# Encoder block on one core: modulation products on TensorE, x first in the load queue, two w_in slabs multiplied together

## The chip, the core and the metric

The kernel runs on one core of a Trainium2 chip. A core has five engines that run side by side and wait for each other through semaphores: TensorE (PE in the profile, with its weight loads as PEld), VectorE (DVE), ScalarE (ACT), GpSimd (POOL) and SyncE (SP), which here only issues transfers. Data lies in SBUF, 128 partitions wide; TensorE writes its results to PSUM. The metric is the device time of one execution in microseconds (us), the median of several runs.

## The reference, cut to what matters

One encoder block for 1024 tokens of width 1024, all in float32. The part that the change touches is the beginning:

```python
mod = jax.nn.silu(c) @ w_ada[l] + b_ada[l]                  # c: (1, 1024), w_ada: (1024, 6 * 1024)
sh1, sc1, gt1, sh2, sc2, gt2 = jnp.split(mod[:, None, :], 6, axis=-1)
h = rmsnorm(x, g_norm1[l]) * (1.0 + sc1) + sh1              # x: (1, 1024, 1024)
x = x + gt1 * mixer_sublayer(h, w_in[l], ...)               # z = h @ w_in, w_in: (1024, 7168); convolutions; merge; w_o
h = rmsnorm(x, g_norm2[l]) * (1.0 + sc2) + sh2
x = x + gt2 * hier_moe(h, ...)                              # top-1 group, top-2 experts, SwiGLU
return rmsnorm(x, g_final)
```

`sh1` and `sc1`, the first 2048 columns of `w_ada`, are needed before the first product with `w_in` can start. The other four parts of `mod` are needed much later.

## The kernel before

Every engine has a program of its own, written out by hand; what sets the order is the order of the instructions on each engine and the semaphores between them. There is no planner.

**Start.** SP issues eight small loads of parameter rows into `prow` (line 395) and then, for each of eight row tiles i, the tile of x into `xn` (line 397) and the two 128x1024 tiles of `w_ada` for rows i*128 and on, columns of sh1 and sc1, into the four buffers of `stream` (`load_tile`, line 351). A tile goes into a buffer only when VectorE has released it (`st_free`). TensorE transposes the parameter rows (line 1492), VectorE copies them to `cols` and puts silu(c) in their column `ROW_C`.

**Turn i of eight.** ScalarE squares and sums a row tile (line 700), takes a root (693), and scales the tile by 1/rms (703); VectorE refines the root (`rms`, lines 977 to 983), copies the transposed tile i-1 from PSUM to `xnT` (`xT_evac`, 987), and adds the two `w_ada` tiles, each times silu(c) of its 128 rows, to `macc1` (lines 998 and 1000). TensorE transposes the scaled tile (line 1499, eight 128x128 pieces).

**Modulation.** After turn 7 TensorE multiplies the 16 pieces of `macc1`, each loaded as the stationary operand, with one column of ones (line 1505), which sums over the partitions and leaves sh1 and sc1 as columns in PSUM (`s_modc`). VectorE adds the biases (1009) and forms `a1` (1011).

**h and its split.** Float32 products are made as three products of rounded halves: `three` (lines 1483 to 1485) multiplies hi by hi, hi by lo and lo by hi. For each of eight k, h is formed twice: ScalarE writes its rounded half `A_hi` (line 719), VectorE (even k, line 1021) or GpSimd (odd k, line 552) the full value `hsc`, and VectorE subtracts (`A_lo`, line 1030). A slab of `w_in` (1024 rows, 128 columns) is loaded into `w_raw`, cast to `w_hi` (line 711) and subtracted to `w_lo` (970).

**Slabs.** `channel` runs eight times over seven kinds of slab. A slab product is 8 k x 2 halves x 3 = 48 products of 128x512. The first one waits for each k of `A_lo`. After that come output products, routing and the experts, which the change leaves as they are.

Of the kernel before, what the change touches and what calls it, by code (L numbers as in the profile page):

```python
# [72 lines left out]
def encoder_block(nc, x, c, w_ada, b_ada, g_norm1, w_in, conv_a, w_a_out, conv_b, b_conv_b, ln_g, ln_b,  # L73
# [17 lines left out]
    with ExitStack() as ctx:  # L91
# [3 lines left out]
        def at(name, offset, shape, dtype):  # L95
            return nc.alloc_sbuf_tensor_at(name, shape, dtype, offset=base + offset)
# [17 lines left out]
        macc1 = at("macc1", oBl + T4, [P, 2, D], F32)  # L114
        hsc = at("hsc", oBl + 6 * T4, [P, 2, S], F32)
        junk0 = at("junk0", oBl + 5 * T4, [P, D], F32)
# [153 lines left out]
        def sem(name):  # L270
            return ctx.enter_context(nc.semaphore(name))
# [12 lines left out]
        s_macc, s_modc, s_h, s_hhi, s_hlo = sem("macc1_ready"), sem("modc_ps"), sem("h_f32"), sem("h_hi"), sem("h_lo")  # L284
# [67 lines left out]

        def wait_tile(eng, m):
            eng.wait_ge(st_full[m % 4], 16 * (m // 4 + 1))
# [32 lines left out]
        def _(sp):  # L387
# [5 lines left out]
            for src, r, n in ((conv_b, 0, KB), (conv_a, ROW_CONV_A, KA), (b_conv_b, ROW_BIAS_B, 1), (ln_g, ROW_LN_G, 1),  # L393
                              (ln_b, ROW_LN_B, 1), (g_norm1, ROW_G1, 1), (b_ada[0:2], ROW_SH, 2), (c, ROW_C, 1)):
                sp.dma_start(prow[r:r + n, :], src).then_inc(s_par, 16)
            for i in range(NT):
                sp.dma_start(xn[:, i, :], x[i * P:(i + 1) * P, :]).then_inc(x_full[i], 16)
                for q in range(2):
                    load_tile(sp, M_ADA1 + 2 * i + q, w_ada[i * P:(i + 1) * P, q * D:(q + 1) * D])
# [4 lines left out]
            sp.wait_ge(s_cols, 2)  # L404
            with sp.Fori(0, KT) as ch:
                for kind in range(NK):
                    s = W_SLOT[kind]

                    held(w_lo_done, ch * NK + (kind - W_BACK[kind] + 1 + CREDIT_SLAB))
                    sp.dma_start(raw3[:, s], slab_in(KINDS[kind], ch)).then_inc(wr_full[s], 16)  # L410
                    if kind in (0, 2, 4, 5):
                        q = (0, 2, 4, 5).index(kind)
                        held(st_free[q], ch + M_ADA2 // 4)
                        sp.dma_start(stream[:, q, :], w_ada[bass.ds(ch * P, P), (2 + q) * D:(3 + q) * D]).then_inc(st_full[q], 16)

# [108 lines left out]
        def _(pool):  # L524
# [164 lines left out]
        def _(act):  # L689
# [5 lines left out]

            act.wait_ge(s_cols, 1)
            a.activation(sig_c[:], cols[:, :, ROW_C], ACT.Sigmoid).then_inc(s_sigc, 1)
            for i in range(NT):
                act.wait_ge(x_full[i], 16)
                a.activation(junk0[:], xn[:, i, :], ACT.Square, accum_out=ss[:, i:i + 1]).then_inc(s_ssq, 1)  # L700
                take_root(0, i)
                act.wait_ge(s_rstd, i + 1)
                a.activation(xn[:, i, :], xn[:, i, :], ACT.Copy, scale=rstd[:, i:i + 1]).then_inc(s_xn, 1)
# [10 lines left out]
            for kind in range(2):  # L714
                split(kind, W_SLOT[kind], 16, CREDIT_SLAB)
# [4 lines left out]
            def channel(ch, last):  # L720
                for kind in range(NK):
# [19 lines left out]
                    if name in ("gate_a", "gate_b"):  # L741
# [6 lines left out]
                    split(None, s, ch * (16 * W_PER_ROUND[s]) + 16 * (over * W_PER_ROUND[s] + W_TURN[k2] + 1),  # L748
                          ch * NK + (kind + 2 - W_BACK[k2] + 1 + CREDIT_SLAB))

            with act.Fori(0, KT - 1) as ch:
                channel(ch, False)
# [187 lines left out]
        def _(dve):  # L940
# [47 lines left out]

            for i in range(NT):
                dve.wait_ge(s_ssq, i + 1)  # L990
                rms(0, i).then_inc(s_rstd, 1)
                if i >= 1:
                    xT_evac(i - 1)
                for q in range(2):
                    m = M_ADA1 + 2 * i + q
                    wait_tile(dve, m)
                    if i == 0:
                        ins = v.tensor_scalar(macc1[:, q, :], tile(m), cols[:, i, ROW_C:ROW_C + 1], None, ALU.mult)
                    else:
                        ins = v.scalar_tensor_tensor(macc1[:, q, :], tile(m), cols[:, i, ROW_C:ROW_C + 1], macc1[:, q, :],  # L1000
                                                     ALU.mult, ALU.add)
# [22 lines left out]
            for k in range(KT):  # L1024
                if k % 2 == 0:
                    dve.wait_ge(s_h, k // 2 + 1)
                else:
                    dve.wait_ge(s_hp, k // 2 + 1)
                dve.wait_ge(s_hhi, k + 1)
                v.tensor_tensor(A_lo[:, k, :], hsc[:, k % 2, :], A_hi[:, k, :].bitcast(F32), ALU.subtract).then_inc(s_hlo, 1)  # L1030
                if k % 2 == 0 and k + 2 < KT:
                    h_even(k + 2)
            dve.wait_ge(s_rows_in, 16)
# [4 lines left out]
            def channel(ch, last):  # L1038
# [8 lines left out]
                for kind in range(NK):  # L1047
# [26 lines left out]
                    if not (last and kind == NK - 1):  # L1074
                        split(W_SLOT[k2], ch * NK + (kind + 3))
                    if kind in (0, 2, 4, 6):
                        q = kind // 2
                        dve.wait_ge(st_full[q], ch * 16 + 16 * (M_ADA2 // 4 + 1))
# [24 lines left out]
            with dve.Fori(0, KT - 1) as ch:  # L1103
                channel(ch, False)
# [373 lines left out]
        def _(pe):  # L1478
# [11 lines left out]
            pe.wait_ge(s_par, 16 * 8)  # L1490
# [3 lines left out]
            for i in range(NT):  # L1494
# [34 lines left out]
            def channel(ch, last):  # L1529
                for kind in range(NK):  # L1530
# [3 lines left out]
                    slab_product(W_SLOT[kind], ps[:, PS_SLOT[kind], :], s_hlo if kind == 0 else None,  # L1534
                                 s_lastk if last and kind == NK - 1 else None).then_inc(pe_slab, 1)

            with pe.Fori(0, KT - 1) as ch:
                channel(ch, False)
# [288 lines left out]
```

## Time and profile before

| | |
|---|---|
| median of 3 runs | 1692.61 us (1691.16 to 1692.96) |
| the profiled execution | 1691.49 us, its span 1689.8 us |
| PE busy | 1584.6 us (94%) |
| DVE busy | 1360.3 us (81%) |
| ACT, POOL busy | 695.4 us (41%), 365.5 us (22%) |
| modulation columns complete in PSUM | 63.6 us from the span's start |
| first product with w_in | 67.4 us |

Times in the trace are counted from the start of the span. The share of busy time says little on its own: the question for this change is at what time TensorE starts its long unbroken run of slab products, and what it waited for until then. PEclk is the granted clock as a share of full speed, 1.00 for 2.4 GHz and 0.50 for 1.2 GHz; the record of it begins with its first change, at about 71.5 us, so up to there the column prints 1.00 whatever the clock was, and the pace of the products has to be read instead.

### The profile page before, as it was taken

The numbers are of one execution on the slowest core, as the hardware profiler recorded it, in microseconds if no ns is written. First come the engines' busy times: TensorE is split into PE (matmuls) and PEld (weight loads), VectorE is DVE, ScalarE is ACT, GpSimd is POOL, SyncE is SP. The second block draws the span as 40 slices with busy tenths as digits, with TensorE's granted clock in tenths as the row PEclk, the third lists the DMA queues.
The fourth block names the chain that finished last, engine by engine and source line by source line (L and its number), as shares of the span: only waits on it lengthen the run. The fifth ranks groups of instructions, "written<-read, shape, count | busy, mean of one in ns | idle before, by whom it ended". The sixth has DMA issues, their size and how long they took to land.

```text
span 1689.8 us, 21438 instructions
## 1 busy us (share of the span) xinstructions
PE 1584.6 (94%) x7093; PEld 1291.7 (76%) x7093; DVE 1360.3 (81%) x1151; ACT 695.4 (41%) x584; POOL 365.5 (22%) x217
## 2 busy tenths in 40 slices
PE   2699999999999999999999988999999999999985
PEld 2588888888888888778878856888887777777774
DVE  5777878697878877988465467999999989989996
ACT  3411011211112012346131135777777666666773
POOL 1101000000000010000000011455454544445451
PEclk9999999999999999999999969999999999999997
DMA  7414233232314233535453248999999999999964
GB/s 251 151 63 137 63 111 105 73 120 87 112 62 137 58 116 114 179 118 187 140 174 138 87 175 310 367 364 372 377 357 351 355 359 358 356 351 359 371 198 163
DMA packets 167196, 351.83 MB, mean 208 GB/s; under 512 B 16907, under 2 KB 90659, under 8 KB 167158
## 3 DMA queue, kind: packets, MB, share of 16 engines
q1 hardware_dynamic: 150888, 309.73, 51.6%
q0 software_dynamic: 16272, 41.62, 8.1%
q8 instruction: 22, 0.36, 0.1%
q14 instruction: 14, 0.11, 0.0%
HBM read 323.32 MB, written 45.62 MB: 218 GB/s over the span
## 4 chain that ended last, share of the span: by engine, by line
PE 61%; DMA 16%; DVE 12%; issue 5%; ACT 3%; POOL 1%; DVEq 0%; SPq 0%; POOLq 0%; ACTq 0%
PE ps L1483 19%; PE ps L1485 19%; PE ps L1484 19%; DMA e_raw<-in_w_down_dram 12%; DMA xg<-d_h,g_idx 3%; DVE e_lo L1368 2%; DVE e_lo L1364 2%; ACT e_hi L854 2%; DVE conv_acc_b L1094 1%; DVE macc L1000 1%; PE ps L1703 1%; POOL g_idx L626 1%; PE ps L1636 1%; DVE B_lo L1179 1%; DMA prow<-in_c_dram 1%
## 5 line engine op out<-in xcount | busy, mean ns | idle before, releaser
L1483 PE MATMUL ps<-A_hi,w_hi 128*128 128x512 f32 x1024 | 400.7, 391 | 4.7 <-DVE A_lo L1030 4.7
L1485 PE MATMUL ps<-A_hi,w_lo 128*128 128x512 f32 x1024 | 399.3, 390 | 0.0
L1484 PE MATMUL ps<-A_lo,w_hi 128*128 128x512 f32 x1024 | 399.3, 390 | 0.0
L1364 DVE TENSOR_TENSOR e_lo<-e_raw,e_hi 128x2048 fp32r<-128x2048 f32 x136 | 309.1, 2286 | 11.5 <-ACT e_hi L848 9.9
L1094 DVE SCALAR_TENSOR_TENSOR conv_acc_b<-glu,colc,conv_acc_b 128x1024 f32<-128x1024 f32 x232 | 298.0, 1284 | 10.2 <-DVE rows L1079 0.5
L848 ACT CAST e_hi<-e_raw 128x2048 fp32r<-128x2048 f32 x136 | 259.7, 1913 | 61.3 <-PE ps L1485 56.6
L1483 PEld LDWEIGHTS ps<-A_hi,w_hi 128*128 128x128 f32 x1024 | 192.8, 188 | 46.0 <-issue 4.4
L1484 PEld LDWEIGHTS ps<-A_lo,w_hi 128*128 128x128 f32 x1024 | 192.8, 188 | 40.4 <-issue 0.5
L1485 PEld LDWEIGHTS ps<-A_hi,w_lo 128*128 128x128 f32 x1024 | 192.7, 188 | 40.2
L1483 PE MATMUL ps<-e_hi,xT_hi 128*128 128x512 f32 x528 | 212.5, 403 | 0.0
L1485 PE MATMUL ps<-e_hi,xT_lo 128*128 128x512 f32 x528 | 207.0, 392 | 0.0
L1484 PE MATMUL ps<-e_lo,xT_hi 128*128 128x512 f32 x528 | 206.3, 391 | 0.0
L1368 DVE TENSOR_TENSOR e_lo<-e_raw,e_hi 128x2048 fp32r<-128x2048 f32 x66 | 150.7, 2285 | 28.4 <-ACT e_hi L854 28.4
L854 ACT CAST e_hi<-e_raw 128x2048 fp32r<-128x2048 f32 x66 | 126.0, 1911 | 92.2 <-DMA e_raw<-in_w_down_dram 67.7
L632 POOL DMA_INDIRECT d_x<-y_sb,s_idx x31 | 86.4, 2786 | 297.2 <-DVE y_sb L1389 286.1
L970 DVE TENSOR_TENSOR w_lo<-w_raw,w_hi 128x1024 fp32r<-128x1024 f32 x72 | 87.9, 1222 | 63.9 <-ACT w_hi L711 60.4
L711 ACT CAST w_hi<-w_raw 128x1024 fp32r<-128x1024 f32 x72 | 73.6, 1047 | 156.8 <-PE ps L1485 154.0
L1483 PE MATMUL ps<-e_hi,hT_hi 128*128 128x512 f32 x264 | 106.6, 404 | 10.5 <-DVE hT_lo L1383 10.4
L1485 PEld LDWEIGHTS ps<-e_hi,xT_lo 128*128 128x128 f32 x528 | 99.4, 188 | 21.7
L1483 PEld LDWEIGHTS ps<-e_hi,xT_hi 128*128 128x128 f32 x528 | 100.1, 190 | 18.6
L1484 PEld LDWEIGHTS ps<-e_lo,xT_hi 128*128 128x128 f32 x528 | 99.7, 189 | 18.9
L1484 PE MATMUL ps<-e_lo,hT_hi 128*128 128x512 f32 x264 | 105.1, 398 | 0.0
(286 smaller groups left out, 2113.6 us busy)
## 6 DMA issues: line engine op xcount, KB each, us to landing
e_raw<-in_w_gate_dram SPq DMA_DIRECT2D x132, 512.0 KB, 6.0
e_raw<-in_w_up_dram SPq DMA_DIRECT2D x132, 512.0 KB, 12.5
e_raw<-in_w_down_dram SPq DMA_DIRECT2D x66, 1024.0 KB, 14.0
w_raw<-in_w_in_dram SPq DMA_DIRECT2D x56, 512.0 KB, 4.2
stream<-in_w_ada_dram SPq DMA_DIRECT2D x48, 512.0 KB, 5.6
xn<-in_x_dram SPq DMA_DIRECT2D x8, 512.0 KB, 6.5
d_short<-conv_acc_a POOLq DMA_DIRECT2D x8, 512.0 KB, 4.0
d_gate_a<-gate_st POOLq DMA_DIRECT2D x8, 512.0 KB, 2.9
```

Source lines behind the costliest of these rows:

```text
L626: g.tensor_copy(g_idx[:, slot:slot + 1], idx_all[:, bass.ds(blk, 1)]).then_inc(p_copy, 1)
L632: g.indirect_dma_start(d_x1, bass.IndirectOffsetOnAxis(ap=idx_ap, axis=0), rows_ap, None, bounds_check=S - 1, oob_is_err=False, compute_op ...
L711: a.copy(w_hi[:, slot, :], w_raw[:, slot, :]).then_inc(w_hi_done, 1)
L848: a.copy(e_hi[:, q, :], e_raw[:, q, :]).then_inc(gu_hi, 1)
L854: a.copy(e_hi[:, 4 + q, :], e_raw[:, 4 + q, :]).then_inc(d_hi, 1)
L970: v.tensor_tensor(w_lo[:, slot, :], w_raw[:, slot, :], w_hi[:, slot, :].bitcast(F32), ALU.subtract).then_inc(w_lo_done, 1)
L1094: lstep(v.scalar_tensor_tensor(conv_acc_b[:], glu[:, t:t + S], w, conv_acc_b[:], ALU.mult, ALU.add))
L1364: v.tensor_tensor(e_lo[:, q, :], e_raw[:, q, :], e_hi[:, q, :].bitcast(F32), ALU.subtract).then_inc(gu_lo, 1)
L1368: v.tensor_tensor(e_lo[:, 4 + q, :], e_raw[:, 4 + q, :], e_hi[:, 4 + q, :].bitcast(F32), ALU.subtract).then_inc(d_lo, 1)
L1483: t.matmul(dst, st_hi, mv_hi, start=first, stop=False)
L1484: t.matmul(dst, st_hi, mv_lo, start=False, stop=False)
L1485: return t.matmul(dst, st_lo, mv_hi, start=False, stop=last)
```

## The change

- SP's queue now begins with x. The tiles of `w_ada` for sh1 and sc1 have places of their own (`ada_a` in the space of `A_hi`, `ada_b`, and the four buffers of `stream` for k = 6 and 7), so none of their loads waits for a release. The first three slabs of `w_in` are loaded in the same run. The small parameter loads go to ScalarE's queue, with `conv_b` in two pieces (30 rows and 1).
- VectorE no longer touches these `w_ada` tiles; `macc1` is gone. TensorE multiplies each 128x128 piece of each tile, as the stationary operand, with the silu(c) column of its rows: 8 k x 2 x 8 pieces, 128 products with one column, each into a PSUM column of its own. VectorE sums the eight k with one TENSOR_REDUCE. The products of k = 0, 1 and 2 stand between the transposes of x, the others behind them.
- ScalarE squares two tiles ahead; VectorE computes mean squares two tiles ahead.
- ScalarE instead of GpSimd writes `hsc` for odd k.
- Slabs 0 and 1 are multiplied together, k by k: 12 products for each k. Slab 2 is split ahead of the first channel. The first turn of `channel` stands outside the loop on each engine.

The diff, cut to its core:

```diff
+        ADA_GROUP = [(0, 1, 2), (3, 4, 5), (6,), (7,)]
+        ADA_IN = [32 * len(ks) for ks in ADA_GROUP]
...
-            for i in range(NT):
+            for i in range(2):
+                load_x(i)
+            load_ada(0)
+            for i in range(2, 4):
+                load_x(i)
+            load_ada(1)
+            for i in range(4, 6):
+                load_x(i)
+            load_ada(2)
+            for i in range(6, NT):
+                load_x(i)
+                load_ada(i - 3)
+            load_ada(5)
+            for kind in range(2):
+                load_in(kind)
+            for k in range(6, KT):
+                load_ada(k)
+            load_in(2)
...
-            pool.wait_ge(s_a1, 1)
-            for k in range(1, KT, 2):
-                if k >= 3:
-                    pool.wait_ge(s_hlo, k - 1)
-                g.tensor_scalar(hsc[:, 1, :], xnT[:, k, :], a1[:, k:k + 1], modc[:, 0, k:k + 1], ALU.mult, ALU.add).then_inc(s_hp, 1)
...
             for k in range(KT):
                 a.activation(A_hi[:, k, :], xnT[:, k, :], ACT.Identity, scale=a1[:, k:k + 1], bias=modc[:, 0, k:k + 1]).then_inc(s_hhi, 1)
+                if k % 2 == 1:
+                    if k >= 3:
+                        act.wait_ge(s_hlo, k - 1)
+                    a.activation(hsc[:, 1, :], xnT[:, k, :], ACT.Identity, scale=a1[:, k:k + 1], bias=modc[:, 0, k:k + 1]).then_inc(s_hp, 1)
...
+            for i in range(2):
+                x_mean_square(i)
             for i in range(NT):
-                dve.wait_ge(s_ssq, i + 1)
-                rms(0, i).then_inc(s_rstd, 1)
+                x_rstd(i)
+                if i + 2 < NT:
+                    x_mean_square(i + 2)
                 if i >= 1:
                     xT_evac(i - 1)
-                for q in range(2):
-                    m = M_ADA1 + 2 * i + q
-                    wait_tile(dve, m)
...
-                    step(ins)
-                    dve.sem_inc(st_free[m % 4], 1)
-            dve.sem_inc(s_macc, 1)
...
             dve.wait_ge(s_modc, 1)
-            step(v.tensor_tensor(modc[:], ps[:, 3, 0:2 * KT].rearrange("p (q k) -> p q k", q=2),
-                                 cols[:, :, ROW_SH:ROW_SC + 1].rearrange("p k q -> p q k"), ALU.add))
+            dve.sem_inc(st_free[3], 1)
+            step(v.tensor_reduce(modc[:].rearrange("p q k -> p (q k)"), ps[:, 3, 0:2 * KT * KT].rearrange("p (i j) -> p j i", i=KT), AX_X, ALU.add))
+            step(v.tensor_tensor(modc[:], modc[:], cols[:, :, ROW_SH:ROW_SC + 1].rearrange("p k q -> p q k"), ALU.add))
...
-            pe.wait_ge(s_macc, 1)
-            pe.wait_ge(s_const, 1)
-            for q in range(2):
-                for k in range(KT):
-                    last = t.matmul(ps[:, 3, q * KT + k:q * KT + k + 1], macc1[:, q, k * P:(k + 1) * P], ones[:, 0:1], start=True, stop=True)
-            last.then_inc(s_modc, 1)
+            def modulation(k):
+
+                g = [k in ks for ks in ADA_GROUP].index(True)
+                pe.wait_ge(st_full[g], ADA_IN[g])
+                for q in range(2):
+                    for j in range(KT):
+                        n = (k * 2 + q) * KT + j
+                        last = t.matmul(ps[:, 3, n:n + 1], ada(k, q)[:, j * P:(j + 1) * P], cols[:, k, ROW_C:ROW_C + 1], start=True, stop=True)
...
+            for i in range(3):
+                x_transpose(i)
+            pe.wait_ge(s_cols, 2)
+            for k in range(3):
+                modulation(k)
+                x_transpose(3 + k)
+            for i in range(6, NT):
+                x_transpose(i)
+            for k in range(3, KT):
+                modulation(k)
...
+            def two_slabs():
+
+                for k in range(KT):
+                    pe.wait_ge(s_hlo, k + 1)
+                    for kind in range(2):
+                        for h in range(2):
...
```

Two places show what moved. The first is TensorE from its start to the first slab product. `prow` are the parameter rows, `xn` the scaled tiles of x, `macc_58` the sums of VectorE, `ada_a`, `ada_b` and `stream` the tiles of `w_ada`. Before:

```order
L1492 MATMUL ps<-ident,prow 128x41 x8
L1499 MATMUL ps<-ident,xn 128x128 x64
L1505 MATMUL ps<-ones,macc_58 128x1 x16
L1537 UNCONDITIONAL_BRANCH
L1537 ISA
```

And after the change:

```order
L1553 MATMUL ps<-ident,prow 128x41 x8
L1560 MATMUL ps<-ident,xn 128x128 x24
L1570 MATMUL ps<-cols,ada_a 128x1 x16
L1560 MATMUL ps<-ident,xn 128x128 x8
L1570 MATMUL ps<-cols,ada_a 128x1 x16
L1560 MATMUL ps<-ident,xn 128x128 x8
L1570 MATMUL ps<-cols,ada_a 128x1 x16
L1560 MATMUL ps<-ident,xn 128x128 x24
L1570 MATMUL ps<-cols,ada_a 128x1 x16
L1570 MATMUL ps<-cols,ada_b 128x1 x32
L1570 MATMUL ps<-cols,stream 128x1 x32
```

The 16 products with one column have become 128, of which 48 stand between transposes and 80 behind the last one.

The second place is VectorE in the turns over x, from the root of one tile to that of the next. Before:

```order
L983 TENSOR_TENSOR rstd<-rstd,newton 128x1
L987 COPY xnT<-ps 128x8x128
L1000 SCALAR_TENSOR_TENSOR macc_58<-stream,cols,macc_58 128x1024 x2
L977 TENSOR_SCALAR msq<-ss 128x1
L980 RECIPROCAL rstd<-root 128x1
```

And after, for the last two tiles and the modulation columns:

```order
L1037 COPY xnT<-ps 128x8x128
L1050 RECIPROCAL rstd<-root 128x1
L1051 SCALAR_TENSOR_TENSOR newton<-rstd,msq 128x1
L1052 TENSOR_SCALAR newton<-newton 128x1
L1053 TENSOR_TENSOR rstd<-rstd,newton 128x1
L1037 COPY xnT<-ps 128x8x128 x2
L1020 TENSOR_TENSOR w_lo<-w_raw,w_hi 128x1024 x2
L1068 TENSOR_REDUCE modc<-ps 128x16
L1069 TENSOR_TENSOR modc<-modc,cols 128x16
```

The two wide products with `stream` are gone from each turn; the copy of transposed tile i-1 still stands behind the root of tile i and ahead of that of tile i+1.

## Rows read from the trace of the kernel before

**Rows 1.** Stretches: busy time (and instructions) of each engine, PEclk, DMA share, GB/s.

```profile
20.00:30.00 10.00, 4.55 (x19) 3.35 (x17) 8.77 (x15) 4.63 (x8) 0.00 (x0) 1.00 0.86 295
...
100.00:200.00 100.00, 100.00 (x443) 82.83 (x442) 80.06 (x65) 15.00 (x15) 4.31 (x4) 1.00 0.28 89
...
4.00:14.00 10.00, 1.04 (x8) 0.93 (x8) 0.50 (x1) 0.27 (x2) 1.48 (x1) 1.00 0.94 342
```

**Rows 2.** Timeline, one turn over x: start, us, engine, line, operation, [idle before <-releaser].

```profile
41.09 0.20 ACT L693 ACTIVATE root<-msq 128x1 f32<-128x1 f32 x1 [2.30 <-DVE msq L977]
...
42.12 1.22 DVE L987 COPY xnT<-ps 128x1024 f32<-128x1024 f32 x1
42.24 1.15 ACT L703 ACTIVATE xn<-xn,rstd 128x1024 f32<-128x1024 f32 x1 [0.94 <-DVE rstd L983]
43.26 2.71 DVE L1000 SCALAR_TENSOR_TENSOR macc<-stream,cols,macc 128x1024 f32<-128x1024 f32 x2
43.29 1.04 ACT L700 ACTIVATE junk<-xn 128x1024 f32<-128x1024 f32 x1
43.44 1.97 PE L1499 MATMUL ps<-ident,xn 128*128 128x128 f32 x8 [3.67 <-ACT xn L703]
```

**Rows 3.** Chain that ended last, from turn 7 on: start, us, what.

```profile
55.09 1.30 DVE macc L1000
...
56.58 7.00 PE ps L1505 x32
63.61 0.19 DVE modc L1009
63.82 0.18 DVE a L1011
```

**Rows 4.** Line 1505, weight load and product: ns min/median/max, first and last start.

```profile
L1505 PEld LDWEIGHTS ps<-ones,macc x32: 288/333/338, 56.6 to 63.1; 128*128 128x128 f32 x32
L1505 PE MATMUL ps<-ones,macc x32: 352/352/373, 56.6 to 63.2; 128*128 128x1 f32 x32
```

**Rows 5.** Timeline of h and the first slab products.

```profile
64.35 1.63 DVE L1021 TENSOR_SCALAR hsc<-xnT,a,modc 128x1024 f32<-128x1024 f32 x1
66.02 1.23 DVE L1030 TENSOR_TENSOR A_lo<-hsc,A_hi 128x1024 fp32r<-128x1024 f32 x1
67.28 0.81 DVE L1021 TENSOR_SCALAR hsc<-xnT,a,modc 128x1024 f32<-128x1024 f32 x1
...
67.39 0.77 PE L1483 MATMUL ps<-A_hi,w_hi 128*128 128x512 f32 x1 [3.82 <-DVE A_lo L1030]
67.95 0.63 PE L1484 MATMUL ps<-A_lo,w_hi 128*128 128x512 f32 x1
...
70.94 0.63 PE L1485 MATMUL ps<-A_hi,w_lo 128*128 128x512 f32 x1
...
72.26 0.39 PE L1483 MATMUL ps<-A_hi,w_hi 128*128 128x512 f32 x1
...
80.51 0.51 PE L1483 MATMUL ps<-A_hi,w_hi 128*128 128x512 f32 x1 [0.41 <-DVE A_lo L1030]
```

**Rows 6.** Timeline of TensorE late in the kernel, router products (line 1636) and transposes (1620).

```profile
960.73 1.07 PE L1620 MATMUL ps<-ident,stream 128*128 128x128 f32 x8
...
972.55 1.87 PE L1636 MATMUL ps<-w_r,s 128*128 128x36 f32 x16
974.26 2.25 PE L1620 MATMUL ps<-ident,stream 128*128 128x128 f32 x16
```

**Rows 7.** Stretches around that place; columns as in rows 1.

```profile
976.40:979.60 3.20, 3.20 (x28) 3.08 (x27) 1.08 (x6) 3.18 (x5) 0.00 (x0) 1.00 1.02 292
979.80:982.40 2.60, 1.00 (x5) 0.86 (x5) 2.53 (x5) 0.00 (x0) 0.19 (x1) 0.50 0.99 354
```

**Rows 8.** Timeline of the parameters and the first tile.

```profile
12.11 1.04 PE L1492 MATMUL ps<-ident,prow 41*128 41x41 f32 x8 [12.11 <-DMA prow<-in_c_dram]
...
15.00 1.28 ACT L693 ACT_TABLE_LOAD   x1
```

More of the change, by code:

```diff
@@ L713, in _ @@
             act.wait_ge(s_cols, 2)
-            for kind in range(2):
+            for kind in range(3):
                 split(kind, W_SLOT[kind], 16, CREDIT_SLAB)
@@ L719, in _, with channel @@
                 a.activation(A_hi[:, k, :], xnT[:, k, :], ACT.Identity, scale=a1[:, k:k + 1], bias=modc[:, 0, k:k + 1]).then_inc(s_hhi, 1)
-            def channel(ch, last):
+                if k % 2 == 1:
+                    if k >= 3:
+                        act.wait_ge(s_hlo, k - 1)
+                    a.activation(hsc[:, 1, :], xnT[:, k, :], ACT.Identity, scale=a1[:, k:k + 1], bias=modc[:, 0, k:k + 1]).then_inc(s_hp, 1)
+            def channel(ch, last, first=False):
                 for kind in range(NK):
@@ L747, in channel @@
                     s = W_SLOT[k2]
-                    split(None, s, ch * (16 * W_PER_ROUND[s]) + 16 * (over * W_PER_ROUND[s] + W_TURN[k2] + 1),
-                          ch * NK + (kind + 2 - W_BACK[k2] + 1 + CREDIT_SLAB))
-            with act.Fori(0, KT - 1) as ch:
+                    if not (first and kind == 0):
+                        split(None, s, ch * (16 * W_PER_ROUND[s]) + 16 * (over * W_PER_ROUND[s] + W_TURN[k2] + 1),
+                              ch * NK + (kind + 2 - W_BACK[k2] + 1 + CREDIT_SLAB))
+            channel(0, False, True)
+            with act.Fori(1, KT - 1) as ch:
                 channel(ch, False)
@@ L1032, in _ @@
                     h_even(k + 2)
+            split(W_SLOT[2], 3)
             dve.wait_ge(s_rows_in, 16)
@@ L1037, in _, with channel @@
             N_STEPS = 1 + 4 + KB - 1 + KA
-            def channel(ch, last):
+            def channel(ch, last, first=False):
                 count = [0]
@@ L1073, in channel @@
                     k2 = (kind + 2) % NK
-                    if not (last and kind == NK - 1):
+                    if not (last and kind == NK - 1) and not (first and kind == 0):
                         split(W_SLOT[k2], ch * NK + (kind + 3))
@@ L1101, in channel @@
                 assert count[0] == N_STEPS, count
-            with dve.Fori(0, KT - 1) as ch:
+            channel(0, False, True)
+            with dve.Fori(1, KT - 1) as ch:
                 channel(ch, False)
@@ L1489, in _ @@
             pe.wait_ge(s_fill, 2)
-            pe.wait_ge(s_par, 16 * 8)
+            pe.wait_ge(s_par, 16 * 9)
             for k in range(KT):
@@ L1493, in _, with x_transpose @@
             last.then_inc(s_parT, 1)
-            for i in range(NT):
+            def x_transpose(i):
                 pe.wait_ge(s_xn, i + 1)
@@ L1528, in _, with channel @@
                 6: (act_evac, 4, CREDIT_ACT_EVAC + 2)}
-            def channel(ch, last):
+            def two_slabs():
[3 more added lines that the diff above has]
+                        for h in range(2):
+                            cols_h = slice(h * H, (h + 1) * H)
+                            last = three(ps[:, PS_SLOT[kind], cols_h], w_hi[:, W_SLOT[kind], k * P:(k + 1) * P], w_lo[:, W_SLOT[kind], k * P:(k + 1) * P],
+                                         A_hi[:, k, cols_h], A_lo[:, k, cols_h], k == 0, k == KT - 1)
+                        if k == KT - 1:
+                            last.then_inc(pe_slab, 1)
+            def channel(ch, last, first=False):
                 for kind in range(NK):
@@ L1533, in channel @@
                     pe.wait_ge(w_lo_done, ch * NK + (kind + 1 + CREDIT_SLAB))
-                    slab_product(W_SLOT[kind], ps[:, PS_SLOT[kind], :], s_hlo if kind == 0 else None,
+                    if first and kind == 0:
+                        continue
+                    if first and kind == 1:
+                        two_slabs()
+                        continue
+                    slab_product(W_SLOT[kind], ps[:, PS_SLOT[kind], :], None,
                                  s_lastk if last and kind == NK - 1 else None).then_inc(pe_slab, 1)
-            with pe.Fori(0, KT - 1) as ch:
+            channel(0, False, True)
+            with pe.Fori(1, KT - 1) as ch:
                 channel(ch, False)
```

74 lines of the change are left out of this document (54 added, 20 removed).

## Prediction

> **What bounds the kernel now.** I read four views in this order. The stretches come first: from 100 us on TensorE is busy for 100.00 of 100.00 us [rows 1], so the start is worth exactly the time by which that unbroken run begins earlier or later; in the start VectorE is the busy one, 8.77 of 10 us, and TensorE has 4.55. The timeline of one turn over x shows why: a copy of 1.22, two products with w_ada of 2.71 together, the small steps of the root between them, while TensorE's eight transposes take 1.97 and wait 3.67 for ScalarE's scaled tile [rows 2]. The chain then shows what ends the start: VectorE's last product at 55.09, TensorE's products with a column of ones at 56.58 for 7.00 us, and two short VectorE steps at 63.61 and 63.82 [rows 3]. So the modulation columns are complete at 63.6 us. Last comes the path from there to the first slab product at 67.39 [rows 5]: VectorE's h for k = 0 (1.63 us), its A_lo (1.23), then TensorE, at first slowly.
>
> **What one product with one column costs.** This number decides the case. Line 1505 is the same kind of product as the new ones: a 128x128 float32 piece loaded as the stationary operand, one moving column. The program has 16 of them, the trace 32, each with a weight load of its own [rows 4], so a float32 product is two passes. They stand without a pause from 56.58 and take 7.00 us [rows 3], 0.219 us a pass and 0.4375 us a product. The loads last 333 ns in the median and at most 338, overlapping one another [rows 4]; so the load of the weights sets the pace, not the one column.
>
> Is that TensorE's lower clock, and would a longer run raise it? The slab products right behind show the two levels by their pace: from 67.95 to 70.94 seven starts in 2.99 us, 0.427 us each [rows 5], and in the long run 443 in 100 us, 0.226 each [rows 1]; the change comes between, at about 71.5 us, some 4.1 us after the 512-column products began. So the start ran at 1.2 GHz, and 7.00 us of one-column products ahead of it did not raise the clock. The other direction speaks alike: late in the kernel TensorE runs only 36-column products and transposes from 972.55 on [rows 6], is busy for all of 976.40 to 979.60 at a granted clock of 1.00, and has 0.50 right behind [rows 7]. It had not been idle when the clock fell. At the higher level a pass with 36 columns takes 1.87 us / 16 = 0.117 us, and eight transposes take 1.07 [rows 6] where they take 1.97 at the lower one [rows 2].
>
> [...]
>
> **The change, part by part.**
>
> Removed: VectorE's products with w_ada, 2.71 us in each of eight turns [rows 2], the pacing of the loads by them, and the 16 products of 7.00 us.
>
> Added on TensorE: 8 k x 2 x 8 = 128 products, 256 passes, 256 x 0.219 = 56.0 us, 7.0 for each k. That is what VectorE did beside the loads, now done eight times over, since the sum over k no longer comes ahead of the weight loads. Nothing hides it but the wait for x: the first slab product needs all of it.
>
> When can it begin? Two things are needed, and they come together. The third transpose: tiles 0 and 1 of x (1 MB at the 342 GB/s of the first loads [rows 1], after some 3 us) and their squares (1.04 and the read of the sum, about 1.2 each [rows 2]) end at about 8.5; then two tables at 1.28 [rows 8], sigmoid, root, the square of tile 2 and the scaling at 1.15 bring tile 0 to about 14.3; each further tile takes a root, a square and a scaling, 0.20 + 1.2 + 1.15 and gaps, 2.7 us; tile 2 at 19.7, its transposes to 21.7. The w_ada tiles of the first group: they end with the twelfth load, 6.3 MB, 18.4 us at 342 GB/s or 21.3 at 295 [rows 1], behind 1 to 3 us of issue. I take 22 for the first product. Late end: the parameters land no earlier than today, 12.11 [rows 8], which moves the chain to 25 or 26. Early end: 20.
>
> From there TensorE goes in its fixed order: three k of 7.0 with a set of transposes behind each, two more sets, five k: 56.0 + 5 x 1.97 = 65.9 us. One new wait stands in it. VectorE copies transposed tile i-1 ahead of the root of tile i+1, and the sets 3 to 5 now stand behind products, so VectorE waits there with the roots of tiles 5 to 7 queued behind, and ScalarE's scaling behind those. For tile 7 it shows: after set 5 come a copy (1.22), the root (0.94) and the scaling (1.15), 3.3 us, of which set 6 covers 1.97 [rows 2]; TensorE waits 1.4. Sum: 22 + 65.9 + 1.4 = 89.3 us, against 63.6. The end of the modulation moves by **+25.7 us**.
>
> Behind it the change gives something back. GpSimd no longer works beside VectorE: h for k = 0 takes 0.81 instead of 1.63 [rows 5], and a reduction of 128 numbers comes in, about 0.3: -0.5. The first two slabs: before, the first has 4.1 us at the slow pace and waits for A_lo up to k = 7, at 80.51; six products end it at 81.9, the second, 48 x 0.226 = 10.9, at 92.8, 25.4 us after 67.39. Together they are 96 products, 12 for each k; in 4.1 us at 0.427 TensorE does 9.6 of them, the other 86.4 take 19.5, in all 23.6, with A_lo always ahead (ScalarE's three passes of 1.15 for two k are 3.5 us beside TensorE's 24 x 0.226 = 5.4; without that cover a pair would cost 2 us less or more). -1.8, together **-2.3 us**.
>
> At nothing: x first in the queue (its tiles are early, but TensorE stands behind the products), the split of slab 2 ahead of the channel (before, it lay beside the first two slabs), the turn outside the loop, and SP's wait for the buffers of stream, which the products of k = 6 release at about 80 us with the load of slab 3 queued behind; slab 3 is needed some 45 us later.
>
> **The sum.** +25.7 - 2.3 = +23.4 us on the profiled execution's 1691.5 (span 1689.8 and 1.7 around it): 1714.9. That execution lies 1.1 below the median of the runs, so the forecast for the median is **1716**.
>
> **The rivals.**
>
> *The higher clock comes (faster).* If TensorE goes to 2.4 GHz with the first modulation products, 256 x 0.117 = 30.0, five sets of transposes 5.4, and 1.4 make 36.8 us; complete at 58.8, -4.8; with the 2.3 and about 2 more, if the clock lasts into the slabs, -9, 1684. It decides below 0.127 us a pass: there 256 passes cost 32.5, and the modulation is late by just the 2.3 that come back. For it: the new run is much longer than 7 us. Against it: rows 4, and the fall in rows 7 under wider products than these. 0.05.
>
> *The higher clock comes in the middle.* Half the passes at each level: 43 instead of 56 us, 1703; earlier, down to no change. 0.05, of which 0.02 within the noise.
>
> *The start is later.* Parameters or the first group of w_ada only at 26: 1720. It is a part of the forecast's case, a chance of 0.15.
>
> *The change does not bring TensorE's work behind the loads, but beside them.* If nothing ever waited, TensorE would still have 56.0 + 8 x 1.97 = 71.8 us of its own from about 12: 84, 1711. That is the lower end while the pace is 0.219. 0.1, also within the case.
>
> **How the numbers follow.** Slower at the lower clock, with all its starts: 0.90, from 1710 to 1722 by the ends above and 1 or 2 us in either direction for the moment at which the clock rises in the slabs. The range goes 1708 to 1722. A measurement of this kernel tells some 0.2%, 3.4 us, from no change: faster 0.05, same 0.02, slower 0.93.
>
> **What would show it.** In the new trace, the 256 passes with one column at 0.219 us each, 7.0 us for each k and no idle time between the last five; the modulation columns at about 89 us (87 to 93); the first transposes' end at about 22; a wait of about 1.4 us on ScalarE's tile 7; from the first slab product 23.6 us to the 96th; and nothing else moved after that. The forecast is wrong if the passes come at 0.12 us, or if the products begin well ahead of 20 or behind 26 us.

## The result and the profile after

The changed kernel takes 1712.76 us (median of 4 runs, 1711.47 to 1718.05) against 1692.78 beside it (4 runs, 1691.16 to 1694.01): 1.0124 times as long, 95% interval 1.0101 to 1.0148. 1716 had been predicted, 1708 to 1722. The profiled execution took 1711.47, its span is 1709.8, 20.0 more than that of before. The head of its page (busy us, share of the span, instructions):

```profile
span 1709.8 us, 21770 instructions
...
PE 1628.5 (95%) x7317; PEld 1337.4 (78%) x7317; DVE 1338.9 (78%) x1136; ACT 693.1 (41%) x583; POOL 362.2 (21%) x213
```

TensorE is busy 43.9 us more and the kernel is 20 us longer; VectorE is busy 21.4 us less, and that buys nothing. Where the time lies is seen in the start, in the timeline of TensorE (start, us, line, operation, idle time before and its releaser), to be held against [rows 3, 5]:

```profile
21.07 1.09 PE L1560 MATMUL ps<-ident,xn 128*128 128x128 f32 x8 [1.03 <-ACT xn L747]
22.00 5.39 PE L1570 MATMUL ps<-cols,ada_a 128*128 128x1 f32 x32
...
49.26 1.09 PE L1560 MATMUL ps<-ident,xn 128*128 128x128 f32 x8 [1.59 <-ACT xn L747]
50.19 6.20 PE L1570 MATMUL ps<-cols,ada_a 128*128 128x1 f32 x32
56.25 13.79 PE L1570 MATMUL ps<-cols,ada_b 128*128 128x1 f32 x64
69.91 13.79 PE L1570 MATMUL ps<-cols,stream 128*128 128x1 f32 x64
87.37 0.77 PE L1544 MATMUL ps<-A_hi,w_hi 128*128 128x512 f32 x1 [3.67 <-DVE A_lo L1089]
...
111.31 0.39 PE L1544 MATMUL ps<-A_hi,w_hi 128*128 128x512 f32 x1
```

The products with w_ada run from 22.00 to 69.91 + 13.79 = 83.70 with one wait of 1.59 us; before, the modulation columns stood at 63.6. The last row is the 97th slab product, the first behind slabs 0 and 1. The same product of before, in its timeline:

```profile
92.92 0.39 PE L1483 MATMUL ps<-A_hi,w_hi 128*128 128x512 f32 x1
```

So 20.1 us stand at the end of the modulation, 20.0 at the first slab product (87.37 against 67.39) and 18.4 at the 97th. The pace shows in the row of line 1570 (product with `ada_b`: ns min/median/max, first and last start):

```profile
L1570 PE MATMUL ps<-cols,ada_b x64: 352/352/352, 56.3 to 69.7; 128*128 128x1 f32 x64
```

Sixty-three steps from 56.3 to 69.7: 0.213 us a pass. The stretches (length, busy time and count of PE, PEld, DVE, ACT, POOL; granted clock; DMA share; GB/s):

```profile
20.20:23.40 3.20, 2.33 (x22) 2.33 (x22) 2.93 (x8) 3.20 (x7) 0.00 (x0) 1.00 1.02 408
24.00:47.00 23.00, 23.00 (x110) 23.00 (x111) 4.93 (x14) 5.09 (x10) 0.00 (x0) 0.50 0.75 261
47.60:50.80 3.20, 1.61 (x16) 1.54 (x15) 1.90 (x5) 2.74 (x3) 0.29 (x1) 1.00 0.01 3
51.00:83.00 32.00, 32.00 (x152) 32.00 (x151) 2.88 (x3) 1.03 (x2) 0.46 (x1) 0.50 0.23 62
```

TensorE is busy for 32.00 of 32.00 us with these passes, and its clock stays at 1.2 GHz. It was at 2.4 GHz in two short stretches. Each holds a set of transposes and reaches into the first products behind it; the 1.09 for eight transposes confirms the level, against 1.97 at the lower one [rows 2]. Up to the first of them TensorE had run nothing but transposes.

### The profile page after: what moved, and what is told of

It reads as the page before. It is cut to its first block, busy times and chain, and to the rows that moved or that the text cites. A ratio compares the mean times of both kernels' runs of the same rounds, so it can differ in the third digit from the quotient of the medians.

```text
span 1709.8 us, 21770 instructions
## 1 busy us (share of the span) xinstructions
PE 1628.5 (95%) x7317; PEld 1337.4 (78%) x7317; DVE 1338.9 (78%) x1136; ACT 693.1 (41%) x583; POOL 362.2 (21%) x213
## 4 chain that ended last, share of the span: by engine, by line
PE 65%; DMA 17%; DVE 9%; issue 4%; ACT 4%; POOL 1%; DVEq 0%; ACTq 0%; POOLq 0%; SPq 0%
PE ps L1544 19%; PE ps L1546 19%; PE ps L1545 19%; DMA e_raw<-in_w_down_dram 14%; PE ps L1570 3%; DVE e_lo L1429 2%; DMA xg<-d_h,g_idx 2%; ACT e_hi L904 2%; DVE conv_acc_b L1154 1%; DVE e_lo L1425 1%; PE ps L1800 1%; PE ps L1733 1%; POOL g_idx L658 1%; DVE B_lo L1240 1%; ACT e_hi L898 1%
## 5 line engine op out<-in xcount | busy, mean ns | idle before, releaser
L1429 DVE TENSOR_TENSOR e_lo<-e_raw,e_hi 128x2048 fp32r<-128x2048 f32 x66 | 150.8, 2286 | 23.8 <-ACT e_hi L904 23.4
L1546 PEld LDWEIGHTS ps<-e_hi,xT_lo 128*128 128x128 f32 x528 | 99.2, 188 | 21.7
```

The costliest lines, as they stand in the source:

```text
L1429: v.tensor_tensor(e_lo[:, 4 + q, :], e_raw[:, 4 + q, :], e_hi[:, 4 + q, :].bitcast(F32), ALU.subtract).then_inc(d_lo, 1)
L1546: return t.matmul(dst, st_lo, mv_hi, start=False, stop=last)
```

## The experiments

All of them start from the changed kernel. In each comparison the kernel before ran beside it, with a median of 1690 to 1692 us.

### The changed kernel once more

The two short stretches at 2.4 GHz had not been foreseen. This run, without an edit, asks whether they are there each time.

> The changed kernel itself, for more of its runs. Theory A (the time went into 256 weight loads of the one-column products, most of them at 1.2 GHz, where the profiled run of it has one 0.213 us after another; the clock is at 2.4 GHz only for two stretches of 3.4 us behind transposes that stand close together): runs without those two stretches are longer by what they save, some 4 to 6 us, so the runs fall into two groups, about 1711 to 1713 us and about 1718, the latter with the higher mean clock in the list because the record of the clock then starts later. Rival B (the slow single run was a disturbance): one group at 1712 and no tie between time and clock.

Measured: 1715.62 us (median of 4, 1713.24 to 1716.62), 1.0136 times before (1.0119 to 1.0153). In this profile the clock did not rise in the start, by the pace in TensorE's timeline:

```profile
20.63 1.97 PE L1560 MATMUL ps<-ident,xn 128*128 128x128 f32 x8 [1.03 <-ACT xn L747]
22.39 6.82 PE L1570 MATMUL ps<-cols,ada_a 128*128 128x1 f32 x32
...
51.08 1.97 PE L1560 MATMUL ps<-ident,xn 128*128 128x128 f32 x8 [1.50 <-ACT xn L747]
52.84 6.83 PE L1570 MATMUL ps<-cols,ada_a 128*128 128x1 f32 x32
...
73.18 13.79 PE L1570 MATMUL ps<-cols,stream 128*128 128x1 f32 x64
90.64 0.76 PE L1544 MATMUL ps<-A_hi,w_hi 128*128 128x512 f32 x1 [3.67 <-DVE A_lo L1089]
```

The third and the last set of transposes take 1.97 instead of 1.09, the 32 passes behind the third 6.82 instead of 5.39, and the modulation ends at 86.97, 3.3 us later than in the first profile. So the program has two courses in its start. The granted clock of a whole run tells them apart in part, since its record starts with the first change: four runs at 0.960 to 0.963 took 1711.47 to 1715.20 us (mean 1713.1), four at 0.980 to 0.984 took 1713.24 to 1718.05 (mean 1716.0). The 2.9 us between the means fit the 3.3 of the traces, though two runs of the first group and one of the second lie in the other's range. The groups are closer than the 4 to 6 us that had been expected, and only the two profiled executions show the courses themselves.

### Three k fewer

If the passes are what holds the start, leaving out a known number must bring the slabs forward by just their time. The products of k = 3, 4 and 5 are left out and their columns are zero, so three eighths of sh1 and sc1 are missing.

```diff
+            step(v.memset(ps[:, 3, 0:2 * KT * KT], 0.0))
...
-            for k in range(3, KT):
+            for k in range(6, KT):
                 modulation(k)
```

> The changed kernel without the modulation products of k = 3, 4 and 5 (their PSUM columns are zeroed instead, so the modulation lacks three eighths of its sum). Theory A: 48 products, 96 passes at 0.213 us, 20.5 us less: 1692 us. Rival C (the time went into the wait for loads and the chain of ScalarE and VectorE over x, and TensorE's products lie beside it): the products of k = 6 and 7 would still end at about the same time, 1709 to 1713 us.

Measured: 1678.34 us (1674.74 to 1679.64), well below what was expected. The start did as expected:

```profile
66.81 0.77 PE L1545 MATMUL ps<-A_hi,w_hi 128*128 128x512 f32 x1 [3.67 <-DVE A_lo L1090]
```

87.37 - 66.81 = 20.56 us for 96 passes, 0.214 each: no other wait took their place. (Both profiles have the two short rises of the clock.) The rest of the gain is of another kind. With other modulation values the tokens can go to other experts, and the groups of the page show one block of expert work less (this kernel first, the changed kernel below):

```profile
L1545 PE MATMUL ps<-e_hi,xT_hi 128*128 128x512 f32 x512 | 206.4, 403 | 0.0
```

```profile
L1544 PE MATMUL ps<-e_hi,xT_hi 128*128 128x512 f32 x528 | 212.2, 402 | 0.0
```

Sixteen products fewer here and eight in the group with `hT_hi` (256 instead of 264), each in three forms: 72 x 0.226 = 16.3 us, about the 14 that the total has left over. The time of this run therefore measures two things, and only its start is used.

### A wide float32 product behind each eight

Two theories of the low clock: it goes with the one-column products, or it is low here whatever runs. One product with 512 moving columns, float32, stands behind each eight of one column; its result goes unused.

```diff
+                    if not (k == KT - 1 and q == 1):
+                        last = t.matmul(ps[:, 2, 0:H], ident[:], ada(k, q)[:, 0:H], start=True, stop=True)
```

> The changed kernel with one more product behind each eight one-column products but the last: 512 columns, float32, into a PSUM place that nobody reads. Work is only added: 15 products of two passes. Theory A, with the clock as the cause: wide products bring 2.4 GHz, a one-column pass then takes 0.107 to 0.117 us, the 256 take 27 to 30 us instead of 52, the added ones 13, and the time falls to about 1700 to 1703 us. If the clock stays low for all of it: 15 x 2 x 0.85 = 26 us more, 1738. Rival D (the weight load itself sets 0.213 us whatever the clock): the added work at the higher clock only, 1726.

Measured: 1736.01 us (1734.87 to 1736.67), 1.0258 times before (1.0241 to 1.0275). TensorE's stretch from 37.5 on was busy throughout and had 0.50:

```profile
33.90:37.10 3.20, 3.20 (x25) 2.72 (x25) 1.61 (x6) 1.24 (x2) 0.00 (x0) 1.00 1.03 406
37.50:54.00 16.50, 16.50 (x60) 13.19 (x61) 1.83 (x5) 1.24 (x2) 0.00 (x0) 0.50 0.15 44
```

The clock rose three times for about 3 us, and with the wide products among the passes it was at 0.50 for the rest. The 15 of them took 26.8 us of TensorE's time (1.84 each at the lower level), and the modulation ended at 108.5 us, 24.8 later than in the first profile. That is close to the 1738 us expected for a clock that stays low; this run does not tell the two theories apart.

### Six bf16 products behind each eight

The same with much more of it: six products of 512 columns in bf16 behind each eight, 90 in all, all of them work that nothing needs.

```diff
+            g.memset(fill_b[:], 1.0)
...
+                    if not (k == KT - 1 and q == 1):
+                        for f in range(6):
+                            last = t.matmul(ps[:, 2, 0:H], fill_b[:, 0:P], fill_b[:, 0:H], start=True, stop=True)
```

> The changed kernel with six more products behind each eight one-column products but the last, each bf16, 512 columns, one pass, into a PSUM place that nobody reads: 90 added products. The single wide product of two passes did not bring the clock up for good. Theory A: if these do, a pass takes 0.107 us, the 256 take some 28 us, the added ones 90 x 0.22 = 20 us, together 48 against 54: the kernel does more and takes no longer, 1706 to 1712 us. If the clock stays at 1.2 GHz: 90 x 0.43 = 39 us more, 1752. Rival D (the weight load takes 0.213 us at either level): 1732 to 1735 us.

Measured: 1713.38 us (1708.61 to 1717.87), 1.0145 times before (1.0129 to 1.0161). The stretches, and under them rows of TensorE's timeline at either level:

```profile
27.00:50.50 23.50, 21.01 (x163) 17.67 (x166) 8.30 (x19) 6.44 (x8) 0.95 (x1) 1.00 0.59 197
51.00:64.00 13.00, 13.00 (x49) 9.28 (x47) 1.37 (x2) 0.00 (x0) 0.00 (x0) 0.50 0.00 0
65.00:84.00 19.00, 18.85 (x140) 15.28 (x142) 0.00 (x0) 0.00 (x0) 0.00 (x0) 1.00 0.27 80
```

```profile
40.51 1.84 PE L1572 MATMUL ps<-cols,ada_a 128*128 128x1 f32 x16
42.21 1.46 PE L1575 MATMUL ps<-fill_b 128*128 128x512 bf16 x6
...
52.51 3.41 PE L1572 MATMUL ps<-cols,ada_a 128*128 128x1 f32 x16
55.78 2.72 PE L1575 MATMUL ps<-fill_b 128*128 128x512 bf16 x6
```

Now the clock is at 2.4 GHz for most of the start. From the first of 16 passes to the first bf16 product behind them it is 1.70 us at the higher level (40.51 to 42.21), 0.106 a pass, and 3.27 at the lower (52.51 to 55.78), 0.204. That measures the disputed price: the pass follows the clock. And the clock, low under the passes alone, was at 2.4 GHz for most of the time with these products between them. The kernel does 90 products more than the changed one and takes as long, a little more than the 1706 to 1712 us expected. It fell back to 0.50 at about 51 us, behind the wait for tile 7, and stayed there for 13 us with the same work in hand, so the work alone does not decide when it rises.

### The sum on VectorE again, all else changed

If the move of the products to TensorE is the whole loss, undoing that part alone must bring the time below before.

```diff
+                if i >= 2:
+                    add_ada([0, 1, 2][(i - 2) // 2], i % 2)
...
+            for k in [3, 4, 5, 6, 7]:
+                add_ada(k, 0)
+                add_ada(k, 1)
+            dve.sem_inc(s_macc, 1)
...
-            for k in range(3, KT):
-                modulation(k)
+            pe.wait_ge(s_macc, 1)
...
+            for q in range(2):
+                for j in range(KT):
...
+                    last = t.matmul(ps[:, 3, n:n + 1], macc1[q][:, j * P:(j + 1) * P], ones[:, 0:1], start=True, stop=True)
```

> The changed kernel with the sum over k back on VectorE (16 products of 1.3 us from the new places of w_ada, then 16 one-column products on TensorE as in the kernel before); x first, squares ahead, ScalarE's hsc, two slabs together and the third split ahead stay. Theory A: VectorE has 18 us for x and 21 for the products behind 13 us, 52 us; 7 us of one-column products at 1.2 GHz bring the modulation to 59 instead of 63.6 us of the kernel before; with 1.8 us from the two slabs 1686 us, 3 less if the clock is up. Rival C (x first and the other parts cost something of their own): 1693 us or more.

Measured: 1688.03 us (10 runs, 1684.35 to 1692.93), 0.9981 times before (0.9968 to 0.9995). TensorE's timeline:

```profile
53.78 3.58 PE L1585 MATMUL ps<-ones,macc1a 128*128 128x1 f32 x16 [14.96 <-DVEq L1080]
57.22 3.55 PE L1585 MATMUL ps<-ones,macc1b 128*128 128x1 f32 x16
64.01 0.77 PE L1559 MATMUL ps<-A_hi,w_hi 128*128 128x512 f32 x1 [3.23 <-DVE A_lo L1104]
```

The first slab product comes at 64.01, 3.4 us ahead of before. So the loss of the change lies in the 112 added products, and its other parts together are worth a little: 1688.03 against 1691.37 beside it. Of these parts only the two slabs are taken apart, below. TensorE waits 14.96 us for VectorE ahead of the sum: idle time that the next run uses.

### Shared between the two engines

VectorE adds seven of the eight k; TensorE multiplies k = 3 in its wait, 32 passes; VectorE finishes sh1 ahead of sc1, so that half of the last products lie beside its work.

```diff
+            for q in range(2):
+                for k in [4, 5, 6, 7]:
+                    add_ada(k, q)
+                dve.sem_inc(s_macc, 1)
...
+            for k in [3]:
                 modulation(k)
...
+            for q in range(2):
+                pe.wait_ge(s_macc, q + 1)
+                for j in range(KT):
...
+                    last = t.matmul(ps[:, 3, n:n + 1], macc1[q][:, j * P:(j + 1) * P], ones[:, 0:1], start=True, stop=True)
```

> The kernel with the sum on VectorE again, but k = 3 left to TensorE's one-column products (16, in the time in which it waits), and VectorE's columns of sh1 finished ahead of those of sc1, so that TensorE sums them over the partitions meanwhile. Theory A: VectorE has two products of 1.3 us less, and 3.5 of the 7 us of TensorE at the end lie beside VectorE: the modulation is complete at 55 us instead of 60.8 (the kernel before 63.6), and the time is 1682 us, some 10 below the kernel before. Rival C (something else in the start holds the first slab product): no faster than the 1688 of the sum on VectorE alone.

Measured: 1680.96 us (5 runs, 1678.55 to 1682.35), 0.9942 times before (0.9928 to 0.9955).

```profile
39.23 6.83 PE L1586 MATMUL ps<-cols,ada_a 128*128 128x1 f32 x32
46.33 3.54 PE L1597 MATMUL ps<-ones,macc1a 128*128 128x1 f32 x16 [0.28 <-DVEq L1080]
51.86 3.57 PE L1597 MATMUL ps<-ones,macc1b 128*128 128x1 f32 x16 [1.99 <-DVEq L1080]
58.91 0.77 PE L1560 MATMUL ps<-A_hi,w_hi 128*128 128x512 f32 x1 [3.47 <-DVE A_lo L1105]
```

The first slab product is at 58.91, 8.5 us ahead of before. The same products on the same engine are free where TensorE waits (the sum of VectorE is still 0.28 us behind them), and cost 0.213 us a pass at 1.2 GHz where it does not.

### Slabs one after the other

How much of the gain in the first two slabs, for which the prediction had 1.8 us, comes from multiplying them together?

```diff
-                    if first and kind == 0:
-                        continue
-                    if first and kind == 1:
-                        two_slabs()
-                        continue
-                    slab_product(W_SLOT[kind], ps[:, PS_SLOT[kind], :], None,
+                    slab_product(W_SLOT[kind], ps[:, PS_SLOT[kind], :], s_hlo if first and kind == 0 else None,
```

> The changed kernel with slabs 0 and 1 one after the other again, as before. Theory A: from the first slab product to the 97th it takes 25 us or more instead of the 23.9 that the changed kernel takes, because the first slab outruns A_lo; the time goes up by 1 to 2 us, which a single run can hardly tell: the trace is to be read.

Measured (one run): 1710.61 us, and in the timeline

```profile
90.52 0.77 PE L1544 MATMUL ps<-A_hi,w_hi 128*128 128x512 f32 x1 [3.67 <-DVE A_lo L1089]
...
102.83 0.50 PE L1544 MATMUL ps<-A_hi,w_hi 128*128 128x512 f32 x1 [0.39 <-DVE A_lo L1089]
...
115.20 0.39 PE L1544 MATMUL ps<-A_hi,w_hi 128*128 128x512 f32 x1
```

115.20 - 90.52 = 24.68 us for 96 products, against 23.94 with the slabs together and 25.53 before. These totals hold the moment at which the clock rises in the slabs as well: with the slabs together they go from 23.6 (a wide float32 product) to 24.6 us (shared) where the slabs begin at 1.2 GHz. What the merge is worth is read from the waits for A_lo. Without it two stand in this trace, ahead of the products at 99.43 and 102.83, and with the slower steps behind them they cost about 1.0 us; the trace with the slabs together has none. So of the 1.6 us that the change gains here, about 1.0 come from the merge and 0.6 stay without it, from an A_lo that is ready earlier. At least 25 us had been expected in all; the clock rose 3.9 us after the first slab product here, 4.5 in the first profile, which is worth 0.2 us.

### All transposes ahead of the products

Does the order of the change, with products between the transposes and its wait for tile 7, cost something?

```diff
-            for i in range(3):
+            for i in range(NT):
                 x_transpose(i)
             pe.wait_ge(s_cols, 2)
-            for k in range(3):
-                modulation(k)
-                x_transpose(3 + k)
-            for i in range(6, NT):
-                x_transpose(i)
-            for k in range(3, KT):
+            for k in range(KT):
                 modulation(k)
```

> The changed kernel with all eight sets of transposes ahead of all modulation products. Theory A: the last set ends at about 36 us (VectorE and ScalarE no longer wait for sets behind products), 128 products at 0.427 us follow without a pause, 54.6 us, the modulation is complete at 91 us instead of 84 to 87: 1717 to 1719 us. Rival C (the interleaving, with VectorE's wait for sets 3 to 5, is what costs): earlier than 84 us and under 1711.

Measured (one run): 1718.84 us; the modulation ends at 90.4:

```profile
34.05 1.96 PE L1560 MATMUL ps<-ident,xn 128*128 128x128 f32 x8 [1.51 <-ACT xn L747]
35.79 27.30 PE L1570 MATMUL ps<-cols,ada_a 128*128 128x1 f32 x128
...
76.61 13.79 PE L1570 MATMUL ps<-cols,stream 128*128 128x1 f32 x64
94.07 0.77 PE L1544 MATMUL ps<-A_hi,w_hi 128*128 128x512 f32 x1 [3.67 <-DVE A_lo L1089]
```

54.6 us of products in one run, from 35.79 to 90.4, at the low pace to the end: a longer run of these products did not bring the higher clock here, and the order of the change is worth 3.4 us over this one (86.97 in its profile without a rise).

### Shared, with bf16 products in TensorE's waits

The two findings together: the shared sum, and bf16 products that nothing needs in the places where TensorE would wait for VectorE.

```diff
             for i in range(NT):
                 x_transpose(i)
+                fill_b16(3)
...
+                fill_b16(6)
+            for q in range(2):
+                pe.wait_ge(s_macc, q + 1)
+                for j in range(KT):
...
+                    last = t.matmul(ps[:, 3, n:n + 1], macc1[q][:, j * P:(j + 1) * P], ones[:, 0:1], start=True, stop=True)
...
+                fill_b16(8)
```

> The kernel with the sum shared between VectorE and TensorE, with bf16 products of 512 columns (into a PSUM place that nobody reads) in TensorE's waits: three behind each set of transposes, six behind each eight products of k = 3, eight behind each eight products of VectorE's sums. Theory A: the clock stays at 2.4 GHz through the start, the last eight one-column products take 1.75 us less and the first slab's products lose no 2 us to the low clock: 1677 us, 4 below the shared sum without them and 13 to 14 below the kernel before. If the clock does not stay up, the added products delay the path by up to 4 us: 1681 to 1685.

Measured: 1678.22 us (6 runs, 1674.30 to 1679.97), 0.9916 times before (0.9901 to 0.9931), the lowest median of this study.

```profile
44.97 1.95 PE L1601 MATMUL ps<-ones,macc1a 128*128 128x1 f32 x16 [0.16 <-DVEq L1082]
...
50.59 3.42 PE L1601 MATMUL ps<-ones,macc1b 128*128 128x1 f32 x16 [1.93 <-DVEq L1082]
53.88 3.57 PE L1584 MATMUL ps<-fill_b 128*128 128x512 bf16 x8
57.48 0.53 PE L1562 MATMUL ps<-A_hi,w_hi 128*128 128x512 f32 x1
```

```profile
50.80:57.60 6.80, 6.77 (x25) 4.24 (x24) 5.16 (x12) 2.84 (x3) 0.00 (x0) 0.50 0.79 251
```

The first slab product is at 57.48, and the 97th at 79.39, 21.9 us behind it, since the slabs now begin at 2.4 GHz (0.53 for the first instead of 0.77). The clock fell at 50.8 and was back at 57.6, so the second half of the sum was still paid at the lower pace. Against the shared sum alone the 97th product is 4.1 us earlier (83.53 there): 1.4 by the earlier start, 2.7 by the faster slabs. The medians differ by 2.7, but the two kernels ran at different times, each beside the kernel before (1690.20 and 1691.83 us), and the intervals of their ratios just touch: that the bf16 products pay is shown by the traces more than by the times.

## Why the prediction was right, and by how much its terms were off

**The mechanism held.** A pass with one column costs 0.213 us, the clock is at 1.2 GHz for nearly all of the products, nothing hides them but the wait for x, and everything behind moves with them. Fewer products moved the first slab product by just their time, the return of the sum to VectorE took the loss away, and with bf16 products between them, at 2.4 GHz, a pass took about half. That the columns hardly count shows in [rows 6]: sixteen passes with 36 columns take 1.71 us from their first start to the next product, 0.107 each, against 0.106 with one column at the same level. That it is the weight load which sets this pace was argued in the prediction; no run here takes the load away.

**The first product** was put at 22 and came at 22.00 and 22.39, the former partly by luck: ScalarE waited 3.27 us for the parameters, so that tile 2 was ready at 21.07 instead of 19.7, but its transposes then gave way after 0.93 us, at the higher clock. The products did not wait for w_ada. **The new wait for tile 7**, 1.4 predicted, was 1.59 and 1.50, on the path described.

**256 passes at 0.219 us, 56.0 us**: the second profile, in which the clock never rose, has 54.2 (6.68 + 6.69 + 6.68 + 6.68 + 13.66 + 13.79, from one start to the next). The mistake is in the divisor: the 7.00 us of [rows 3] hold the whole last product, and a sum of starts has only the steps, 0.213. (The 0.117 for the higher level has the same slip; it is 0.107.) **Five sets of transposes at 1.97, 9.9 us**: 8.9, for the same reason; a set that is followed without a pause gives way after 1.74. Together 2.8 us too much.

**No clock at 2.4 GHz in the start**: wrong in the first profile, right in the second. Where the clock rises around the third and the last set of transposes, the products and transposes take another 3.0 us less, the wait is 0.1 longer, and the first product starts 0.4 sooner. The prediction had the full rise and a half of it as rivals, not two short ones; 83.70 instead of 89.3 is 2.8 for the two divisors and 3.3 for this, less 0.5 for the later start and the longer wait of the second profile against the forecast. Why it rises in one execution and not in another is not shown here.

**Given back, 2.3 us**: 1.75 came. The two slabs took 23.94 us (23.6 predicted) instead of 25.53. From the end of the modulation to the first slab product it takes 3.67 against 3.82 [rows 5], a gain of 0.15 instead of 0.5: h was faster without GpSimd, as predicted, but the reduction (0.30) came in and VectorE's A_lo now waits for ScalarE's A_hi. The chain shows it (start, us, what):

```profile
83.84 0.30 DVE modc L1068
...
84.65 1.25 ACT A_hi L763
86.00 1.24 DVE A_lo L1089
87.37 0.77 PE ps L1544
```

**Nothing else moved** was not quite so. At the 97th product the first profile is 18.4 us behind before and the second 21.7 (114.64 against 92.92); at the end of the span it is 20.0 and 24.2 (1714.0 against 1689.8). The differences arise far behind the start. The four products of the statistics in the timelines, before, in the first profile and in the second:

```profile
709.84 1.96 PE L1547 MATMUL ps<-conf_sum,mean_w 128*128 128x512 f32 x4 [0.59 <-DVE conf L1098]
```

```profile
729.59 3.23 PE L1644 MATMUL ps<-conf_sum,mean_w 128*128 128x512 f32 x4 [1.96 <-DVE conf L1158]
```

```profile
731.72 1.96 PE L1644 MATMUL ps<-conf_sum,mean_w 128*128 128x512 f32 x4 [0.77 <-DVE conf L1158]
```

By there the distance in the first profile is 19.75, 1.4 more than at the 97th product, by the longer wait ahead of these four; and they run at the lower clock, 1.3 us longer. In the second profile, of the same program, the wait is 0.77, the four take 1.96 and the distance is 21.88, as good as at the 97th product: so the execution makes this difference, not the change. The other 2.3 us of the second profile arise later, for the most part among the experts: from 1075.0 to 1081.4 us its clock is at 0.50, and the profile of the kernel before has 1.00 at that place (1050.0 to 1062.0). Nor has the changed kernel with its slabs one after the other such a stretch there, so the products on TensorE do not bring it each time; whether the change has a part in it is not shown. Runs of one kernel side by side differ by 3 us (four of before) to 7 us (thirteen). So 1716 against 1712.76 holds two errors that partly cancel: the start was put 2.3 to 5.6 us too late, the rest 2 to 3 us too short. That the sum came so close is to that extent luck.

**Rules of the Trainium skill beside the traces.** By the Trainium skill's page "TensorE: Matmul & The Clock Gate", section "Why this matters for your kernels", products without a pause such as these would have been at 2.4 GHz. The trace does not agree: 32.00 of 32.00 us busy at 0.50, and a run of 54.6 us without a rise when all products stand together. The Trainium skill, same page, section "LDWEIGHTS (loading the stationary operand)", gives 107 ns for a load of 128 columns; measured is 0.213 us a float32 pass at 1.2 GHz and 0.106 at 2.4, so the figure is met at the higher level alone. The Trainium skill, same page, "Part 4: PE-mode transpose", says that transposes do not bring the full clock; here it came at 20.2 us, when TensorE had run nothing but transposes.

## What to carry to other kernels

Before work is moved to an idle engine, count what it costs there per item and where that engine's idle time lies: 32 passes in TensorE's wait were free, 256 of them reached 20 us beyond it. A float32 pass with one moving column costs here what one with 36 costs (0.106 and 0.107 us at 2.4 GHz), so reduce ahead of the products (sum over k first, then multiply) rather than behind them. And take a pace from starts, not from a block's whole duration, where the result of the last instruction comes late.

## What was not expected of the hardware

- The clock rose behind sets of eight 128x128 float32 transposes that stood 2 to 3 us apart (20.2 to 23.4 and 47.6 to 50.8 us at 1.00) in one execution, and in another one of the same program, with the same sets, it did not.
- One float32 product of 512 columns (two passes, 2.05 us at the lower level) behind 16 passes of one column left the clock at 0.50 for most of the time; with six bf16 products of 512 columns (1.46 us together at the higher level) in the same place it was at 1.00 for most of it. Number, type and time differ between the two, so which of them decides stays open.
- With the same work in hand the clock stayed at 0.50 for 13 us (51 to 64) and then rose.
